# Two units of a chunked scan share one VectorE drain, with C B products one unit later and three banks for state products

### Which function is being tuned?

```python
def ssd_chunked(xs, dt, A, Bm, Cm, h0):
    ...
    seg = jnp.exp(jnp.where(tri, acum[..., :, None] - acum[..., None, :], -jnp.inf))
    xdt = x * dtc[..., None].astype(x.dtype)
    cb = jnp.einsum('bclgn,bcsgn->bcgls', Cc, Bc)
    y_diag = jnp.einsum('bcgrls,bcsgrp->bclgrp', cb[:, :, :, None] * seg, xdt)
    decay_end = jnp.exp(acum[..., -1:] - acum)
    states = jnp.einsum('bcsgn,bcgrs,bcsgrp->bcgrpn', Bc, decay_end, xdt)
    chunk_decay = jnp.exp(acum[..., -1])

    def step(h, inp):
        dec, st = inp
        return dec[..., None, None] * h + st, h

    h_last, h_prev = lax.scan(step, h0, (jnp.moveaxis(chunk_decay, 1, 0), jnp.moveaxis(states, 1, 0)))
    h_prev = jnp.moveaxis(h_prev, 0, 1)
    y_off = jnp.einsum('bclgn,bcgrpn,bcgrl->bclgrp', Cc, h_prev, jnp.exp(acum))
    y = (y_diag + y_off).reshape(b, L, SSD_HEADS, SSD_HEADDIM)
    return y, h_last
```

### What does the change do?

VectorE walks over pairs: a slim unit's state is held until the full unit that follows. At a full unit it issues, without a drain between, the sum of exponentials of the next full unit, the decay of the held state, the first product of Y and the decay of this unit's state; then one drain; then the held state's sum, the next unit's weights, the sum of Y and this unit's state sum. The C B products go into one bank and are made one full unit later, after the Y products that free it; the bank that this leaves is a third one for the state products.

```diff
@@ -1342,8 +1342,8 @@
         st_s, new_s, xd_s = st.sem("state_part"), st.sem("state_new"), st.sem("x_scaled")
         block = st.block()
         spread_at = lambda u, d: ps[:, d, :]
-        cb_at = lambda u: ps[:, 2 + u % 2, 0:P]
-        state_at = lambda k: ps[:, 6 + k % 2, 0:W]
+        cb_at = lambda u: ps[:, 2, 0:P]
+        state_at = lambda k: ps[:, (3, 6, 7)[k % 3], 0:W]
 
         def y_free(eng, n):
 
@@ -1432,10 +1432,10 @@
                 if has_y(n):
                     mm.then_inc(y_s, 1)
                 if n in nth:
-                    cb(nth[n] + 2)
+                    cb(nth[n] + 1)
                 if has_state(n):
-                    if st_count[n] > 2:
-                        pe.wait_ge(new_s, st_count[n] - 2)
+                    if st_count[n] > 3:
+                        pe.wait_ge(new_s, st_count[n] - 3)
                     if g == 0:
                         pe.wait_ge(b_in[m % 2], 16 * (m // 2 + 1))
                     pe.wait_ge(xd_s, 4 * scaled_steps.index(m) + g // 2 + 1)
@@ -1445,7 +1445,6 @@
             front(0)
             cb(0)
             front(1)
-            cb(1)
             for n in range(len(units)):
                 if n in nth:
                     front(nth[n] + 2)
@@ -1575,44 +1574,81 @@
             dve.drain().then_inc(blocked, 1)
             four = lambda x, e: x.rearrange("p (h e) -> p h e", e=e)
 
-            def weights(u):
-
-                if u >= len(full):
-                    return
-                a, b = ex[:, u % 3, 0, :], ex[:, u % 3, 1, :]
-                dve.wait_ge(cb_s, u + 1)
-                dve.wait_ge(exp_s, 2 * u + 2)
-                dve.tensor_tensor(a, a, b, ALU.add)
-                dve.drain()
-                dve.tensor_tensor(four(a, P), four(a, P), cb_at(u).unsqueeze(1).broadcast_to([P, HPG, P]), ALU.mult).then_inc(mt_s, 1)
-
-            weights(0)
-            for n, (m, d, i, c, g) in enumerate(units):
+            def join(u):
+
+                if u < len(full):
+                    dve.wait_ge(exp_s, 2 * u + 2)
+                    dve.tensor_tensor(ex[:, u % 3, 0, :], ex[:, u % 3, 0, :], ex[:, u % 3, 1, :], ALU.add)
+
+            def weigh(u):
+
+                if u < len(full):
+                    a = ex[:, u % 3, 0, :]
+                    dve.wait_ge(cb_s, u + 1)
+                    dve.tensor_tensor(four(a, P), four(a, P), cb_at(u).unsqueeze(1).broadcast_to([P, HPG, P]), ALU.mult).then_inc(mt_s, 1)
+
+            def heads(x, n):
+                m, d, i, c, g = units[n]
                 hs = d * H + g * HPG
-                heads = lambda x: x[:, c, hs:hs + HPG].unsqueeze(2).broadcast_to([P, HPG, HD])
-                if n in nth:
-                    u = nth[n]
-                    weights(u + 1)
-                    if d == 1 and u >= 2 and units[full[u - 2]][1] == 1:
-                        dve.wait_ge(yadd_s, add_count[full[u - 2]])
-
-                    dst = t.y[:, c, g * W:(g + 1) * W] if d == 0 else y2[:, u % 2, :]
-                    dve.wait_ge(y_s, y_count[n])
-                    if i > 0:
-                        dve.tensor_tensor(four(y1, HD), four(ps[:, 4 + n % 2, 0:W], HD), heads(ea), ALU.mult)
-                        dve.drain()
-                        dve.tensor_tensor(dst, ps[:, 4 + n % 2, W:2 * W], y1, ALU.add).then_inc(full_s, 1)
-                    else:
-                        dve.tensor_copy(dst, ps[:, 4 + n % 2, W:2 * W]).then_inc(full_s, 1)
+                return x[:, c, hs:hs + HPG].unsqueeze(2).broadcast_to([P, HPG, HD])
+
+            def decay(n):
+
+                m, d, i, c, g = units[n]
+                if has_state(n) and i > 0:
+                    sv = state[:, g * W:(g + 1) * W]
+                    dve.tensor_tensor(four(sv, HD), four(sv, HD), heads(dec, n), ALU.mult)
+
+            def renew(n):
+
+                m, d, i, c, g = units[n]
                 if has_state(n):
                     dve.wait_ge(st_s, st_count[n])
                     sv, new = state[:, g * W:(g + 1) * W], state_at(st_count[n])
                     if i > 0:
-                        dve.tensor_tensor(four(sv, HD), four(sv, HD), heads(dec), ALU.mult)
-                        dve.drain()
                         dve.tensor_tensor(sv, new, sv, ALU.add).then_inc(new_s, 1)
                     else:
                         dve.tensor_copy(sv, new).then_inc(new_s, 1)
+
+            def off_part(n):
+
+                if units[n][2] > 0:
+                    dve.tensor_tensor(four(y1, HD), four(ps[:, 4 + n % 2, 0:W], HD), heads(ea, n), ALU.mult)
+
+            def sum_y(n):
+
+                m, d, i, c, g = units[n]
+                u = nth[n]
+                if d == 1 and u >= 2 and units[full[u - 2]][1] == 1:
+                    dve.wait_ge(yadd_s, add_count[full[u - 2]])
+                dst = t.y[:, c, g * W:(g + 1) * W] if d == 0 else y2[:, u % 2, :]
+                if i > 0:
+                    dve.tensor_tensor(dst, ps[:, 4 + n % 2, W:2 * W], y1, ALU.add).then_inc(full_s, 1)
+                else:
+                    dve.tensor_copy(dst, ps[:, 4 + n % 2, W:2 * W]).then_inc(full_s, 1)
+
+            join(0)
+            dve.drain()
+            weigh(0)
+            held = None
+            for n, (m, d, i, c, g) in enumerate(units):
+                if n not in nth:
+                    held = n if has_state(n) else None
+                    continue
+                join(nth[n] + 1)
+                if held is not None:
+                    dve.wait_ge(st_s, st_count[held])
+                    decay(held)
+                dve.wait_ge(y_s, y_count[n])
+                off_part(n)
+                decay(n)
+                dve.drain()
+                if held is not None:
+                    renew(held)
+                    held = None
+                weigh(nth[n] + 1)
+                sum_y(n)
+                renew(n)
 
 
 def project_add(env, base, X, hT, kd, gate=None, norm=None, load=None, out=None, ahead=None):
```

### What did one profiled run look like?

How to read it: one execution, slowest core, us unless ns; L and a number is a source line. 1 busy time by engine, 2 the same in 40 slices (tenths; PEclk the granted TensorE clock), 3 DMA queues, 4 the chain that set the end, 5 groups by cost and what they waited for, 6 DMA issues and landing times. The chain is left out here.

```text
span 3297.2 us, 42389 instructions
## 1 busy us (share of the span) xinstructions
PE 3134.9 (95%) x17000; PEld 2051.0 (62%) x17000; DVE 1368.3 (41%) x2165; ACT 979.6 (30%) x2192; POOL 858.9 (26%) x602
## 2 busy tenths in 40 slices
PE   7999999999999999999899799888999999899999
PEld 4778887778733333337687333333777767678887
DVE  4038877884221111115874221111627864443321
ACT  4111225763222121214463201001443342432212
POOL 5333334760001101032401000000432224234443
PEclk9999999999999999999999899999999999999999
DMA  7544455444399999984303999999222323132230
GB/s 262 181 147 141 161 194 173 164 144 154 139 364 404 393 397 395 402 298 154 139 2 135 371 421 421 421 421 385 100 87 86 106 83 142 58 115 102 76 137 37
DMA packets 273040, 701.47 MB, mean 213 GB/s; under 512 B 16112, under 2 KB 63052, under 8 KB 270284
## 3 DMA queue, kind: packets, MB, share of 16 engines
q1 hardware_dynamic: 264588, 676.63, 53.7%
q0 software_dynamic: 6528, 16.78, 2.0%
q10 hardware_dynamic: 1728, 5.33, 0.4%
HBM read 649.39 MB, written 49.32 MB: 212 GB/s over the span
## 5 line engine op out<-in xcount | busy, mean ns | idle before, releaser
L794 PE MATMUL ps<-h_parts,weights_high 128*128 128x512 f32 (+3 forms) x2560 | 737.7, 373 | 2.9 <-PEq L270 2.6
L135 POOL TENSOR_TENSOR weights_low<-ring,weights_high 128x1024 fp32r<-128x1024 f32 (+1 forms) x209 | 510.9, 2448 | 721.3 <-ACT weights_high L128 709.5
L794 PEld LDWEIGHTS ps<-h_parts,weights_high 128*128 128x128 f32 (+2 forms) x2560 | 461.6, 188 | 107.2 <-issue 15.2
L794 PE MATMUL ps<-h_parts,weights_low 128*128 128x512 f32 (+2 forms) x1280 | 476.0, 372 | 0.0
L2517 PE MATMUL ps<-area 128*64 128x512 f32 (+1 forms) x1728 | 298.7, 595 | 0.2
L794 PEld LDWEIGHTS ps<-h_parts,weights_low 128*128 128x128 f32 (+1 forms) x1280 | 240.2, 188 | 45.9
L128 ACT ACTIVATE weights_high<-ring 128x1024 fp32r<-128x1024 f32 x135 | 141.1, 1053 | 253.0 <-PE ps L794 234.0
L2517 PEld LDWEIGHTS ps<-area 128*64 128x64 f32 (+1 forms) x1728 | 88.0, 123 | 195.2 <-issue 195.2
L2732 PE MATMUL ps<-area 128*64 128x512 f32 x832 | 188.9, 607 | 15.3 <-ACT area L2823 7.0
L794 PE MATMUL ps<-weights_high,h_parts 128*128 128x512 f32 x608 | 196.4, 398 | 0.5 <-DVE h_parts L3837 0.5
L1282 DVE SCALAR_TENSOR_TENSOR area<-area,param_columns 128x772 f32<-128x772 f32 x128 | 184.2, 1439 | 9.9 <-issue 0.4
(11 more groups left out here) (542 smaller groups left out, 5016.5 us busy)
## 6 DMA issues: line engine op xcount, KB each, us to landing
area<-in_moe_w SPq DMA_DIRECT2D x106, 2048.0 KB, 23.8
ring<-in_moe_w SPq DMA_DIRECT2D x51, 2048.0 KB, 24.1
weight_parts<-in_moe_w SPq DMA_DIRECT2D x34, 2048.0 KB, 24.2
ring<-in_ada_w SPq DMA_DIRECT2D x24, 2048.0 KB, 8.5
ring<-in_ssd_in_w SPq DMA_DIRECT2D x12, 2048.0 KB, 8.1
ring<-in_w_in SPq DMA_DIRECT2D x11, 2048.0 KB, 7.7
ring<-in_w_ffn_in SPq DMA_DIRECT2D x10, 2048.0 KB, 7.8
area<-x_dram SPq DMA_DIRECT2D x12, 1024.0 KB, 7.5
```

Source lines behind the costliest of these rows:

```text
L135: pool.tensor_tensor(lo, views[k][:, ks, cols], hi, ALU.subtract).then_inc(self.low_p, 1)
L794: mm = pe.matmul(out, a, b, start=start and n == 0, stop=stop and n == 2)
```

### What were the times without the change?

| | |
|---|---|
| Median of three runs | 3294.03 us |
| Span of the profiled execution | 3297.2 us |
| TensorE / VectorE / ScalarE / GpSimd busy, whole span | 3134.9 / 1368.3 / 979.6 / 858.9 us |
| First and last start of L1587 (48 times, one per pair of units) | 537.6 and 714.9 us, a mean pitch of 177.3 / 47 = 3.77 us |
| Wait of TensorE's weight load of L1422 for VectorE's L1604, 537 to 720 us | 18.1 us in 30 waits |
| Wait of VectorE's L1602 for TensorE's L1430, 537 to 720 us | 3.4 us in 6 waits |

### Faster or slower?

The kernel now needs 0.57% more time.

The changed kernel took 3312.31 us (median of four runs, 3310.23 to 3316.28) against 3294.01 us (median of four): ratio 1.0057, interval 1.0045 to 1.0068, so 18 us slower. The profiled execution has a span of 3314.5 us.

A forecast was written before the change was run, and what follows sets the result against it. VectorE and TensorE were both taken as nearly full in the scan's middle steps. 32 pairs x 0.17 = 5.5 us won, with 0.5 to 1 us perhaps given back, made 5 us less: 3289 us, range 3281 to 3296.

The forecast's parts named there:

- The forecast loop of 3.9 us a pair: Scan's middle steps: 2.20 us on VectorE, 1.53 us on TensorE and some 0.15 us of signalling make 3.9 us.
- 3.95 to 4.0 were forecast for a pair: Pitch of a pair in the scan's middle steps, to fall from about 4.15 us to about 3.95 to 4.0.
- The forecast gain of 5 us: All that is won in the scan moves the kernel's end: 5 us less, 3289 us.
- About 0.15 us per drain: VectorE in the scan: a drain lengthens a 256-wide operation's pitch from 0.34 to 0.49 us; three fewer per pair.
- 0.17 us a pair: Gain per pair in the scan outside the first and last steps: 32 x 0.17 = 5.5 us.
- The weights that stand behind Y in the last steps: Last steps of the scan: weights behind Y instead of ahead of it may give back 0.5 to 1 us.
- The way to the other side: Loop longer as its decay meets GpSimd and TensorE's waits add: 4.3 us a pair, 3299 us; slower 0.14.

### Why was the prediction wrong?

**The main cause: VectorE waits for GpSimd.** VectorE's operations with two inputs in SBUF stand until the GpSimd operation at work ends, and the new order issues them at the worst places. In the two kernels all 49 sums of exponentials that took over 0.79 us ended 0.54 to 0.55 us after the end of a GpSimd operation, and all 68 decays of the state over 0.52 us ended 0.28 us after one. The decays rose from a mean of 517 to 864 ns and the sums of exponentials from 830 to 977 ns, while operations that read one operand from PSUM kept their length (the sum of the state 425 ns before and 419 ns after, the weights 688 and 679 ns). With GpSimd's operations cut to a few columns the same decays take 427 ns and the same sums 700 ns in the changed kernel, and it takes 3282.87 us, against 3284.1 us for the kernel before with the same cut: the loss of 18 us vanishes with GpSimd's work. That GpSimd's own results came too late is not the reason: TensorE waited 0.8 us in all for its scaled X in the changed kernel, 1.1 us before.

Against the means with the cut the changed kernel lost 64 x (864 - 427) ns + 48 x (977 - 700) ns = 41.3 us to GpSimd, the kernel before 64 x (517 - 426) ns + 48 x (830 - 702) ns = 12.0 us. The 29.3 us between them, less 103 drains of about 0.15 us = 15.5 us, is 13.8 us. That is a rough estimate, near the 15.4 us by which the scan grew.

The Trainium skill states this in "SBUF — State Buffer", section "🔬 SBUF: two separate sides": VectorE, in an operation with two SBUF inputs, and GpSimd, in one that reads SBUF as all of its operations here do, use one pair of ports, which is locked and not shared out; the one that starts first keeps it for its whole instruction and the other stands still. The trace agrees: a sum of exponentials issued at 607.14 us, while a GpSimd operation ran until 607.71, ended 0.54 us after that. The same page, section "Who interferes with whom", leaves out operations with one SBUF input at most, and those are the ones that kept their 419 and 679 ns in the changed kernel.

**Why the order matters.** Before, the three SBUF operations of a pair had operations on PSUM between them, and one of them, a decay, stood right behind the sum of Y, ahead of the GpSimd work that this sum releases. In the change the held decay (that of the slim unit's state) follows the sum of exponentials directly: all 32 of these decays were long, mean 1.03 us. The own decay (that of the full unit's state) comes one short operation later (mean 0.70 us). The next sum of exponentials starts 0.66 us after the start of the sum of Y, just when GpSimd has been released: in 28 of 40 cases a GpSimd operation started 0.50 us after that start, against 10 of 40 before. Of the sums 34 of 48 were longer than 0.8 us, against 15 of 48 before. With both decays moved to places of their own, one of them behind the sum of Y, the kernel took 3292.82 us, ratio 1.0001 (0.9990 to 1.0011) to the kernel before, at full GpSimd work and with one drain more. With the own decay alone moved it took 3300.83 us, ratio 1.0016 (1.0006 to 1.0026).

**The forecast loop of 3.9 us a pair: this step failed.** The prediction added up a loop from Y through VectorE and TensorE back to Y. It took the own decay in it at 0.34 us, 0.49 us with its drain, and left the sum of exponentials and the held decay outside, at no cost to the pitch. Over the 31 pairs with all eight operations the starts show 0.75 us for the own decay with its drain, 0.92 us for the sum of exponentials and 0.97 us for the held decay. All eight add up to 4.58 us, where 3.95 to 4.0 were forecast for a pair. VectorE was busy 29.48 of 30 us: its own work set the pitch, and no longer the loop. By the pitches of the kernel before, the eight would take about 3.4 us (an estimate), which would have fitted inside 3.9. With GpSimd's work cut TensorE's product from the state starts 3.81 us apart, which fits the loop as it was summed. At full work it waits as well for what VectorE does beside it: in the pair at 608 us the Y products were there at 608.49 and VectorE reached them at 609.36, still in the held decay.

**The forecast gain of 5 us: failed too, without GpSimd.** About 0.15 us per drain was right as a pitch, and that little of it would reach the end was right as well. Two sizes were off. The forecast passed on 0.17 us a pair. With GpSimd's work cut in both kernels, the 30 intervals from one sum of Y to the next inside the middle steps fell from 117.62 to 114.76 us, 0.10 us a pair. With both decays moved, at full GpSimd work, they fell from 125.65 to 123.19 us, 0.08 us a pair. That is 2.9 and 2.5 us. The weights that stand behind Y in the last steps were to give back 0.5 to 1 us; there the six intervals (three in the last step of each direction) grew from 16.2 to 18.3 us, in the changed kernel, with both decays moved and with GpSimd's work cut alike. So 2.1 us went back, with the cut a further 1.4 us in the first steps and the turns between steps, and nothing was left of the gain: with GpSimd's work cut, the changed kernel and the kernel before stand at the same ratio, 0.9970. Most of what the drains took turned into idle time: VectorE's wait for the Y products grew from 4.2 to 19.7 us, beside a TensorE that was busy 158.44 of the 160 us from 540 to 700 us. The kernel before loses about 10 us of its scan to GpSimd (177.8 us against 167.8 with the cut).

**The way to the other side was named, but priced too low.** The prediction saw a decay of 0.67 us that met GpSimd, and gave slower 0.14 and 3299 us. It counted one decay inside the loop; there were three operations per pair to count, two of them newly placed where GpSimd is at work. At the 4.3 us a pair that it named the scan was to lose 5 us; the pairs took 4.58 us and the kernel 3312.31 us.

### What carries over to other kernels?

Where GpSimd is busy most of the time beside VectorE, sort VectorE's operations into those that read two operands from SBUF and those that read one from PSUM, and keep the first kind apart. The held decay took 1.03 us on average directly behind a sum of exponentials, and 0.58 us behind a product that reads PSUM (with both decays moved). Place them ahead of the signal that releases GpSimd, or far behind it: in the changed kernel the 32 sums of exponentials that started 0.66 us after the start of the sum of Y had a mean of 1.00 us. With the own decay moved in front of them they started 1.1 us or more after it and had a mean of 0.72 us, and that decay, 0.33 us after it and ahead of GpSimd, one of 0.52 us. And before drains are batched away, look at what ends the other engine's waits: freed beside a full TensorE, VectorE mostly waited longer.

### What did the runs show of the hardware?

GpSimd gets its turn between two VectorE operations in a row: 32 of 32 decays directly behind a sum of exponentials were long, though VectorE issued nothing in between. Their mean was 1.03 us in the changed kernel, 1.02 us with the own decay moved, and 0.43 us with GpSimd's work cut. The record of a waiting operation simply becomes longer (a decay took 0.41 to 1.29 us); it is shown as busy and not as idle time, and in the list of waits of the scan no line of VectorE names GpSimd. What tells the wait is the end of the record: 0.28 us after the end of a GpSimd operation for a decay, 0.54 to 0.55 us for a sum of exponentials.

Where GpSimd is not in the way, an operation behind a 256-wide one starts 0.33 to 0.34 us after it without a drain, ahead of the end of that one's record of 0.41 to 0.42 us, and 0.49 us after it with a drain. Both figures stand in the kernel before and, with the own decay moved, in the changed order (603.95 to 604.44 us with a drain); what changed was how long an operation stood before it could begin.
